# Weight loads between token tiles, the attention output projection by token tile, and several steps in another order

## The diff under test

At the start, the first quad of weights is loaded behind token tiles 0 and 1, and the second behind tiles 2 and 3. Only the identity is loaded ahead by ScalarE's queue; the other constants and masks are loaded behind the first normalisation, and the work on them comes behind the first projection. VectorE no longer waits for all four tiles of x. TensorE, ScalarE and VectorE do the first turns, splits and products in another order. In the output projection, the two blocks of token tile 0 are ended first, then those of tile 1, 2 and 3; tiles 0 and 1 are added with their own instructions, and the weights' `w_lo` split comes behind the second tile's `low`. `begin` waits for fewer halves of the turned tiles, and at two junctions the last tile's turn comes ahead of one more pass of products. VectorE takes one of the GLA's four `gla_high`. Some rotations, moves, gate steps and copies change their place or their engine. The core of the diff:

```diff
@@ -483,9 +486,12 @@
             w_in = w["w_in"][0]
-            for i in range(TT):
-                sp.dma_start(x_tm[:, i], w["x"][0, P * i:P * (i + 1), :]).then_inc(x_in[i], 16)
-            stream("sb_qk", cols(w_in, C_SBQ))
+            p = ph["sb_qk"]
+            for half in range(2):
+                for i in (2 * half, 2 * half + 1):
+                    sp.dma_start(x_tm[:, i], w["x"][0, P * i:P * (i + 1), :]).then_inc(x_in[i], 16)
+                load_quad(p, 0, 0, half, cols(w_in, C_SBQ))
+            load(p, 1, 1, cols(w_in, C_SBQ))
             stream("sb_v", cols(w_in, C_SBV))
@@ -561,6 +564,9 @@
             refine_tiles("h")
+            dma(consts[:, K_ID + P:K_STRICT + P], w["shape_consts"][:, K_ID + P:K_STRICT + P]).then_inc(consts_in, 16)
+            dma(tmp[:, 0:P], w["shape_consts"][:, K_CAUSAL:K_CAUSAL + P]).then_inc(consts_in, 16)
+            dma(masks_f, w["shape_consts"][:, K_MASKS:K_ALL]).then_inc(consts_in, 16)
@@ -788,25 +794,33 @@
                 p, name = ph["sb_qk"], "h"
-                for i in range(TT):
-                    turn_tile(name, i)
-                    if i == TT - 2:
-                        pe.wait_ge(lo_ready, p.q + 1)
-                        pe.wait_ge(turned_lo, turn_base[name] + 4)
-                        multiply_half(a_hi, a_lo, slot_of(p, 0, 0), 4 * (p.b % 2), 0, range(0, 2))
-                multiply_half(a_hi, a_lo, slot_of(p, 0, 0), 4 * (p.b % 2), 0, range(2, 4))
+                s0, s1, bank0 = slot_of(p, 0, 0), slot_of(p, 0, 1), 4 * (p.b % 2)
+                turn_tile(name, 0)
+                turn_tile(name, 1)
+                pe.wait_ge(hi_ready, p.q + 1)
+                pe.wait_ge(turned_hi, turn_base[name] + 4)
+                half_pass(s0, 0, bank0, 0, 0)
+                pe.wait_ge(turned_lo, turn_base[name] + 4)
+                half_pass(s0, 0, bank0, 0, 1)
+                turn_tile(name, 2)
+                pe.wait_ge(lo_ready, p.q + 1)
+                half_pass(s0, 0, bank0, 0, 2)
+                turn_tile(name, 3)
+                pe.wait_ge(turned_hi, turn_base[name] + 8)
+                half_pass(s0, 0, bank0, 1, 0)
                 pe.wait_ge(turned_lo, turn_base[name] + 8)
-                multiply_half(a_hi, a_lo, slot_of(p, 0, 0), 4 * (p.b % 2), 1).then_inc(quad_done, 1)
+                half_pass(s0, 0, bank0, 1, 1)
+                half_pass(s0, 0, bank0, 1, 2).then_inc(quad_done, 1)
                 pe.wait_ge(lo_ready, p.q + 2)
-                multiply(a_hi, a_lo, slot_of(p, 0, 1), 1, 4 * (p.b % 2), 2, False, True).then_inc(quad_done, 1)
-            def begin(name, p):
+                multiply(a_hi, a_lo, s1, 1, bank0, 2, False, True).then_inc(quad_done, 1)
+            def begin(name, p, early=False):
                 bank0 = 4 * (p.b % 2)
                 s0, s1 = slot_of(p, 0, 0), slot_of(p, 0, 1)
                 pe.wait_ge(hi_ready, p.q + 1)
-                pe.wait_ge(turned_hi, turn_base[name] + 4)
+                pe.wait_ge(turned_hi, turn_base[name] + 3)
                 half_pass(s0, 0, bank0, 0, 0, (0, 1))
@@ -818,10 +832,13 @@
                 turn_tile(name, 2)
+                if early:
+                    turn_tile(name, 3)
                 pe.wait_ge(lo_ready, p.q + 2)
                 half_pass(s1, 1, bank0, 0, 2)
-                turn_tile(name, 3)
-                pe.wait_ge(turned_hi, turn_base[name] + 8)
+                if not early:
+                    turn_tile(name, 3)
+                pe.wait_ge(turned_hi, turn_base[name] + 7)
                 half_pass(s0, 0, bank0, 1, 0)
@@ -1088,7 +1105,7 @@
             gemm("w_out", H, True, lambda blk, qi: [(chunk_lo, 2 * qi + 2)], "h_mlp0")
-            begin("h_mlp0", ph["mlp0"])
+            begin("h_mlp0", ph["mlp0"], True)
             mlp("mlp0", "h_mix1", 4)
@@ -1314,18 +1331,21 @@
             pe.wait_ge(lo_ready, p.q + 2)
-            for j in range(TT - 1):
-                rest(1, j, (4, 5))
+            rest(1, 0, (4, 5))
             o_turn(7, DIFF_OUT)
+            rest(1, 0, (6,))
+            rest(1, 1, (4, 5))
             pe.wait_ge(ot_low, 8)
-            for j in range(TT):
-                last = rest(0, j, (7,))
-            last.then_inc(quad_done, 1)
-            rest(1, 0, (6, 7)).then_inc(tile_done, 1)
+            rest(0, 0, (7,))
+            rest(1, 0, (7,)).then_inc(tile_done, 1)
+            rest(0, 1, (7,))
             rest(1, 1, (6, 7)).then_inc(tile_done, 1)
-            rest(1, 2, (6, 7)).then_inc(tile_done, 1)
+            rest(0, 2, (7,))
+            rest(0, 3, (7,)).then_inc(quad_done, 1)
+            rest(1, 2, (4, 5, 6, 7)).then_inc(tile_done, 1)
             rest(1, 3, (4, 5, 6, 7)).then_inc(quad_done, 1)
             turn_tile("h_mlp1", 0)
+            pe.wait_ge(banks_free, p.b + 1)
             turn_tile("h_mlp1", 1)
@@ -1422,17 +1442,22 @@
             def begin_h():
-                for s_ in range(TT + 3):
-                    if s_ < TT:
-                        act.wait_ge(x_in[s_], 16)
-                        square("h", 0, s_, x_tm)
-                    if s_ == 3:
-                        first_split(0)
-                    if s_ >= 3:
-                        high("h", s_ - 3)
+                def stat(i):
+                    act.wait_ge(x_in[i], 16)
+                    square("h", 0, i, x_tm)
+                stat(0)
+                stat(1)
+                high("h", 0)
+                first_split(0)
+                high("h", 1)
+                stat(2)
+                stat(3)
+                high("h", 2)
                 first_split(1)
-            def junction(name, mid_split, last_split):
+                high("h", 3)
+            def junction(name, mid_split, last_split, early_split=lambda: None):
                 tile0, kind, add, adds, turn_, _ = junctions[name]
@@ -1489,7 +1515,7 @@
-            act.dma_start(consts[:], w["shape_consts"][:, 0:K_STRICT + P]).then_inc(ident_in, 16)
+            act.dma_start(consts[:, K_ID:K_ID + P], w["shape_consts"][:, K_ID:K_ID + P]).then_inc(ident_in, 16)
             act.dma_start(g_turn, w["norm_mix"][0].rearrange("(a n) -> a n", a=1).partition_broadcast(P)).then_inc(mix_row_in, 16)
@@ -1734,10 +1762,13 @@
                     split_quad(first_pair + 3 * p + 2)
+                    if t == 0:
+                        o_copy(t)
                     pair_round(p, 0)
                     pair_raw_out(p, 1, 0)
                 else:
-                    o_copy(t - 1)
+                    if t > 1:
+                        o_copy(t - 1)
                     o_square(t - 1)
@@ -1753,8 +1784,6 @@
             diff_exp(6)
-            part_move(0, 0)
-            part_move(0, 1)
             o_guessed(5)
@@ -1777,8 +1806,7 @@
             o_high(7, DIFF_OUT)
-            body(ph["w_o"], 0, 0)
-            junction("h_mlp1", lambda: None, held_split("w_o", 0))
+            junction("h_mlp1", lambda: None, held_split("w_o", 0), lambda: split(ph["w_o"], 0, 0, 0))
             mlp("mlp1", 4 + 16)
@@ -1927,16 +1955,18 @@
             def begin_h():
-                for s_ in range(2, TT + 3):
-                    if s_ == 3:
-                        first_split(0)
-                    if s_ <= TT + 1:
-                        scaled("h", 0, s_ - 2)
-                    if s_ >= 3:
-                        low("h", s_ - 3)
+                scaled("h", 0, 0)
+                scaled("h", 0, 1)
+                low("h", 0)
+                low("h", 1)
+                scaled("h", 0, 2)
+                first_split(0)
+                scaled("h", 0, 3)
+                low("h", 2)
+                low("h", 3)
                 first_split(1)
-            def junction(name, move, rows, mid_split, last_split):
+            def junction(name, move, rows, mid_split, last_split, early=lambda: None, late_split=lambda: None):
@@ -2119,20 +2149,24 @@
                 split_quad(n + 2)
+                if t == 0:
+                    move(g, 0)
+                    move(g, 1)
                 sb_softplus(t + 1)
                 sb_out(t)
-                move(g, 0)
-                move(g, 1)
+                if t:
+                    move(g, 0)
+                    move(g, 1)
                 sb_softplus_lo(t + 1)
                 move(g, 2)
                 move(g, 3)
                 split_quad(n + 3)
                 sb_weights_lo(t + 1)
+                sb_softplus(t + 2)
+                sb_out(t + 1)
                 if t == 0:
                     gate_sum()
-                sb_softplus(t + 2)
-                sb_out(t + 1)
                 move(g + 1, 0)
@@ -2275,9 +2309,18 @@
+            def gla_high(i):
+                for half in range(2):
+                    dve.wait_ge(turned, turn_base["o_gla"] + 2 * i + half + 1)
+                    src = ps[:, 6 - 2 * (i % 2) + half].rearrange("p (a b) -> p a b", a=4)
+                    for n in range(2):
+                        last = ts(a_hi[:, 4 * half + n:4 * half + 4:2, P * i:P * (i + 1)], src[:, n:4:2],
```

(64 more changed lines are left out.)

## The program it belongs to

```python
def rms_norm(x, g):
    xf = x.astype(jnp.float32)
    y = xf * lax.rsqrt(jnp.mean(xf * xf, axis=-1, keepdims=True) + EPS)
    return (y * g.astype(jnp.float32)).astype(x.dtype)

# first block (SEQ 512, D_MODEL 1024, D_FF 4096, all f32)
h = rms_norm(x, norm_mix[layer])
proj = h @ w_in[layer]
(sb_q, sb_k, sb_v, g_q, g_k, g_v, g_out, g_low, gate_sb, gate_gla) = jnp.split(proj, split_points, axis=-1)
o_sb = stick_breaking_attention(...)
log_a = jax.nn.log_sigmoid((g_low @ w_gate_up[layer] + b_gate_up[layer]).astype(f32)) / GLA_GATE_TAU
o_gla = gla_chunked(...)
o_gla = rms_norm(o_gla, gla_norm[layer])
o_gla = o_gla * jax.nn.silu(g_out...)
mix = (jax.nn.sigmoid(gate_sb) * (o_sb @ w_proj_sb[layer])
       + jax.nn.sigmoid(gate_gla) * (o_gla @ w_proj_gla[layer]))
x = x + mix @ w_out[layer]
h2 = rms_norm(x, norm_mlp[layer])
x = x + jnp.square(jax.nn.relu(h2 @ w_ff1[layer])) @ w_ff2[layer]
return rms_norm(x, norm_final)
...
# second block, i = 0 (attention) and i = 1 (short convolution)
h = rmsnorm(x, norm_mixer_pre[i])
if i % N_MIXERS == 0:
    m = diff_attention(...)      # rotation of q and k, two softmaxes, rmsnorm of each head, then @ w_o
else:
    m = short_conv(h, conv_w_in[j], conv_w[j], conv_w_out[j])
x = x + rmsnorm(m, norm_mixer_post[i])
h = rmsnorm(x, norm_mlp_pre[i])
x = x + rmsnorm(sq_relu_mlp(h, mlp_w_up[i], mlp_w_down[i]), norm_mlp_post[i])
```

## The kernel as it stood

| | before |
|---|---|
| median of 3 runs | 2068.15 us (2068.0 to 2068.42) |
| the profiled execution, its time | 2065.21 us |
| the profiled execution, its span | 2063.4 us |
| TensorE busy | 1999.3 us (97%) |
| VectorE busy | 1030.2 us (50%) |
| ScalarE busy | 726.2 us (35%) |
| GpSimd busy | 152.9 us (7%) |
| mean rate of the DMA over the span | 91 GB/s |

### One profiled run, no edit

The page is one execution under the profiler, slowest core; times in us unless marked ns, Lnnn a source line. Parts: engine busy times, 40 slices in busy tenths (PEclk is TensorE's granted clock), DMA queues, the critical chain, the costliest instruction groups (busy, mean ns, idle before and its releaser), DMA issues.

```text
span 2063.4 us, 23442 instructions
## 1 busy us (share of the span) xinstructions
PE 1999.3 (97%) x10061; PEld 1689.5 (82%) x10061; DVE 1030.2 (50%) x938; ACT 726.2 (35%) x773; POOL 152.9 (7%) x203
## 2 busy tenths in 40 slices
PE   6999999999999999999999799999999999999998
PEld 5878888888888888898887688888888878888886
DVE  3437577754443333367775643343363555343335
ACT  3354463343332231344554332231341233232222
POOL 1000132010100000031000300000020011000001
PEclk9999999999999999999999999999999999999999
DMA  5311212122233222332222132332223333322231
GB/s 180 102 41 62 82 62 82 62 103 100 95 103 102 102 94 89 102 97 80 78 67 82 62 107 98 102 102 82 101 81 103 98 96 103 102 102 88 95 102 62
DMA packets 98006, 188.44 MB, mean 91 GB/s; under 512 B 3982, under 2 KB 16288, under 8 KB 97920
## 3 DMA queue, kind: packets, MB, share of 16 engines
q1 hardware_dynamic: 93888, 176.17, 25.6%
q0 software_dynamic: 3744, 10.21, 1.8%
q10 hardware_dynamic: 288, 0.79, 0.1%
HBM read 184.01 MB, written 2.10 MB: 90 GB/s over the span
## 4 chain that ended last, share of the span: by engine, by line
PE 87%; DVE 6%; ACT 3%; POOL 1%; DMA 1%; issue 1%; SPq 0%; POOLq 0%; ACTq 0%; DVEq 0%
PE ps L727 51%; PE ps L905 11%; PE ps L739 5%; PE ps L697 4%; PE ps L764 4%; PE ps L1149 2%; PE ps L1155 1%; PE ps L1009 1%; PE ps L1103 1%; PE ps L933 1%; PE ps L1174 1%; ACT arena L1674 1%; PE ps L1298 1%; DVE w_lo L2056 1%; PE ps L961 1%
## 5 line engine op out<-in xcount | busy, mean ns | idle before, releaser
L1815 DVE TENSOR_TENSOR w_lo<-w_raw,w_hi 128x2048 fp32r<-128x2048 f32 x126 | 288.7, 2292 | 714.0 <-ACT w_hi L1350 713.9
L1350 ACT ACTIVATE w_hi<-w_raw 128x2048 fp32r<-128x2048 f32 x126 | 241.5, 1916 | 820.5 <-PE ps L727 684.2
L727 PE MATMUL ps<-a_hi,w_hi 128*128 128x512 f32 x928 | 361.1, 389 | 0.0
L727 PE MATMUL ps<-a_lo,w_hi 128*128 128x512 f32 x928 | 361.1, 389 | 0.0
L727 PE MATMUL ps<-a_hi,w_lo 128*128 128x512 f32 x928 | 361.0, 389 | 0.0
L727 PE MATMUL ps<-w_hi,h_hi 128*128 128x512 f32 x592 | 230.4, 389 | 0.7 <-DVE h_lo L1859 0.7
L727 PE MATMUL ps<-w_hi,h_lo 128*128 128x512 f32 x592 | 230.3, 389 | 0.0
L727 PE MATMUL ps<-w_lo,h_hi 128*128 128x512 f32 x592 | 230.3, 389 | 0.0
L727 PEld LDWEIGHTS ps<-a_hi,w_hi 128*128 128x128 f32 x928 | 174.2, 188 | 36.1
L727 PEld LDWEIGHTS ps<-a_lo,w_hi 128*128 128x128 f32 x928 | 174.2, 188 | 36.0
L727 PEld LDWEIGHTS ps<-a_hi,w_lo 128*128 128x128 f32 x928 | 174.2, 188 | 36.0
(11 more groups left out here) (355 smaller groups left out, 3282.3 us busy)
## 6 DMA issues: line engine op xcount, KB each, us to landing
w_raw<-in_w_ff SPq DMA_DIRECT2D x32, 1024.0 KB, 5.2
w_raw<-in_mlp_w_up SPq DMA_DIRECT2D x32, 1024.0 KB, 5.3
w_raw<-in_mlp_w_down SPq DMA_DIRECT2D x32, 1024.0 KB, 5.1
w_raw<-in_w_in SPq DMA_DIRECT2D x26, 1024.0 KB, 5.1
w_raw<-in_attn_w_qkv SPq DMA_DIRECT2D x12, 1024.0 KB, 5.2
w_raw<-in_conv_w_in SPq DMA_DIRECT2D x12, 1024.0 KB, 5.2
w_raw<-in_w_proj_gla SPq DMA_DIRECT2D x4, 1024.0 KB, 5.0
w_raw<-in_w_out SPq DMA_DIRECT2D x4, 1024.0 KB, 5.0
```

What stands on the lines that cost most here:

```text
L727: last = mm(ps[:, bank0 + j], left, right, start=(k == 0 and x == 0), stop=(k == QUAD * quads - 1 and x == 2), skip_group_check=halves)
L1350: nc.scalar.activation(w_hi[:, s], w_raw[:, s], ACT.Copy).then_inc(hi_ready, 1)
L1815: tt(w_lo[:, s], w_raw[:, s], w_hi[:, s].bitcast(F32), ALU.subtract).then_inc(lo_ready, 1)
```

## Forecast, written ahead of the run

The prediction took TensorE to bound the kernel, busy in all but 64 us. Its terms, 8.5 + 7 + 2 = 17.5 us, taken from 2068.15 us, gave 2050.6 us, with a range of 2043 to 2058.

## Measured

The kernel now needs 1.1% less time.

The changed kernel took 2044.27 us, the median of 4 runs (2041.98 to 2045.91), against 2068.28 us for the kernel before on the same chip. The ratio is 0.9885, with a 95% interval of 0.987 to 0.9901: 24.0 us or 1.2% faster. The profiled execution took 2041.98 us, the shortest of the four.

What follows compares the result with a forecast made beforehand.

Steps and rivals of the forecast that it cites:

- TensorE bounds the kernel and the change pays only in its gaps: Whole kernel: TensorE is busy in all but 64 us, so the change can only pay by filling those gaps.
- The start gives 8.5 us: Start: weights behind two tiles land near 10 us, first product starts near 14 or 15; 8.5 us saved.
- The output projection gives 7 us: Output projection: tile 0 ended first moves the next stage's first turn 9 or 10 us forward, part returns; 7 us saved.
- Elsewhere 2 us: Small waits elsewhere, such as 2.5 and 1.9 us: moved steps take some and shift others; 2 us saved.
- A new wait may take it back: Long attention stages: new fixed orders hold up TensorE, 13 us of new waits against 8 us gained; slower 0.02.
- the other side: Slower outcome: large terms at half size (8 us) and 13 us of new attention waits, 2073 us; chance of slower 0.02.

## Looking back

### Why the prediction held within its range, and where it was off

The forecast was 2050.6 us with a range of 2043 to 2058, and faster by 17.5 us; measured were 2044.27 us and 24.0 us, inside the range by 1.3 us. The main cause of the outcome is that TensorE, which is busy for nearly the same time in both kernels (1999.3 and 1997.9 us), lost 21.5 of its 53.1 us of waits of 0.15 us and more: it is the limit from end to end, and every microsecond that it waits less ends up in the time. With everything at the start put back alone the kernel took 2052.04 us, with the end of the output projection put back alone 2051.23 us, and with the last heads' moves given back to ScalarE, and VectorE's steps around them in their old order, 2050.66 us, against 2044.27 us. These are the three largest pieces, 7.8, 7.0 and 6.4 us by the medians, and 8.2, 7.1 and 4.0 us when the two profiled executions are compared matmul by matmul.

*TensorE bounds the kernel and the change pays only in its gaps.* Right. None of the delays that were put back was absorbed later: in the trace with the old start, the delay of 8.25 us at the 250th matmul stands in full at the end.

*The start gives 8.5 us.* Right in size: the 250th matmul starts 8.16 us earlier in the changed kernel. The weights landed at 10.5 us and the first product started at 14.64 us, where near 10 and 14 or 15 were estimated. The reason was only partly right. The prediction put the weights' place between the tiles first. With that order of loads alone put back, the kernel took 2045.94 us, only 1.7 us more, and the first quad landed at 12.90 us, where it had landed at 14.99 us before. The larger part comes with the constants and masks that no longer load beside it, VectorE that no longer waits for all tiles, and the new order of steps. That the second half of the tokens holds back part of the gain was right: the first product starts 10 us earlier (14.64 us against 24.51 us by the timeline; the prediction's 24.9 is where a row of the chain begins), the full-width products 8 us earlier. Up to 0.8 us of it hangs on the execution: in two other kernels with the new start unchanged, the first pass of 16 products took 3.69 and 3.58 us instead of 2.15 us, and the 250th matmul started 0.7 and 0.85 us later.

*The output projection gives 7 us.* Right: the stretch around it is 7.06 us shorter in the traces, and 6.6 us longer again when it is put back. The first turn of the next stage moved forward by 8.8 us beyond the lead that the kernel had by then (1156.12 to 1132.18 us is 23.9 us, less 15.2 us), a little less than the 9 or 10 us forecast. Of these, 1.7 us came back up to the second half of the tokens. New waits, which the forecast named, are half of it: TensorE waits 2.91 us in this stretch where it waited 2.07 us, and the wait for the weights' low part, whose split had moved behind the tiles, is 1.04 us instead of 0.35 us. The other half the forecast did not have, and it is for the most part the clock, which was still at its lower level in the first products (granted clock 0.50 from 1133 to 1139.8 us): 16 of them took 3.60 us instead of 2.15 us.

*Elsewhere 2 us.* This is the step that failed. The gain outside the two places was 8.0 us in the traces (23.2 less 8.16 and 7.06). The prediction read two of the small waits, of 2.5 and 1.9 us, and gave 2 us to them and all others together. The largest piece, 4.0 us, is the last heads of the second attention, where VectorE took over two of ScalarE's moves: the wait of 2.50 us that the prediction had read went, by itself more than the whole term, and one of 1.3 us shrank to 0.15 us. The rest: 1.4 us in the gated attention, 1.1 us up to and at the first MLP's junction, 1.45 us at the first pairs of heads, 1.0 us at two later junctions, and a loss of 0.9 us in the first heads. Of these only the first pairs of heads and the gate steps in the first heads were put back (2045.75 and 2044.46 us); for the others the traces show where the time went, and no run shows which moved step did it. The waits outside the two places added up to 20.5 us in the trace before, 14.2 us of them in nine waits of 1.0 us and more, and are 13.7 us after. Going through those nine, with the step that each of them named, would have shown that far more than 2 us was within reach; the prediction looked at two.

*A new wait may take it back.* It did in one place. The change had moved two gate steps, ScalarE's logarithm and VectorE's sum of the gates, behind other work; after them a wait of 2.5 us for VectorE's low part appeared where waits of 2.1 and 0.65 us had shrunk to 0.3 and 0.5 us. With these two steps put back alone the time was the same, 2044.46 us, and the wait had moved to another product (2.44 us). The large loss that the other side needed is in no trace.

### What to carry to other kernels

Where one engine is busy for 97% of the span, sum its waits by place and go through the list: for each, ask whether the step that ended it stands behind one that nobody waits for, on the same engine. The small reorderings together gave 8.0 us here, as much as everything at the start, but moving a step can also only swap one wait for another, as with the gate steps. When two kernels issue the same matmuls, set the n-th beside the n-th: the lead by number tells in one table where the time came from.

### What the runs showed of the hardware

A wait of TensorE of 2.5 us may or may not cost its clock. TensorE's wait for `y_r`, VectorE's low part in the first heads, is 2.52 us in the changed kernel and 2.53 us in the one with everything at the start put back. In the first, the granted clock was 1.00 from 157 to 160 us; in the second it was 0.59 from 166 to 170 us, and the stretch from matmul 250 to 750 took 113.70 us instead of 112.15 us. The timeline of the changed kernel behind the wait:

```profile
157.82 0.86 PE L960 MATMUL ps<-h_hi,ntri 128*128 128x512 f32 x3 [2.52 <-DVE y_r L2100]
...
158.88 0.81 PE L960 MATMUL ps<-y_r,ntri 128*128 128x512 f32 x3
```

and its window (busy time and instructions of five engines, then granted clock, DMA share and GB/s):

```profile
157.00:160.00 3.00, 2.17 (x13) 1.98 (x14) 2.62 (x4) 0.00 (x0) 0.00 (x0) 1.00 0.93 329
```

With the start put back, the same products and the window:

```profile
166.10 0.92 PE L949 MATMUL ps<-h_hi,ntri 128*128 128x512 f32 x3 [2.53 <-DVE y_r L2084]
...
167.47 1.38 PE L949 MATMUL ps<-y_r,ntri 128*128 128x512 f32 x3
```

```profile
166.00:170.00 4.00, 3.90 (x14) 3.52 (x15) 3.51 (x6) 0.48 (x1) 0.00 (x0) 0.59 0.60 224
```

It fell to its lower level (1.2 GHz of 2.4 GHz) behind this wait in three of six profiled executions that had it; in the other two of the three, the granted clock was 0.57 from 159 to 163 us and 0.57 from 160 to 164 us. This is a likely part of why the changed kernel's four runs spread over 3.9 us, while the same instructions ran: their mean granted clock was 0.997 in the two of 2041.98 and 2042.77 us, and 0.995 and 0.996 in those of 2045.77 and 2045.91 us. Where in the kernel it fell is known only of the profiled ones. So a removed wait of this length can be worth some 1.5 us more than its own length: with the last heads' moves put back, 3.6 us of waits made the stretch 5.45 us longer. The Trainium skill, "TensorE: Matmul & The Clock Gate", section "What's actually happening", says that the window in which the clock's monitor looks at TensorE runs freely and does not start over with the kernel, so that the moment of a change of clock varies; the unequal outcomes after equal waits agree with that.
